# A conv and mixture-of-experts layer: banded products one product later, half of each u load earlier, the first expert's low halves on VectorE, a prefix as one scan

### What is the reference?

```python
# conv mixer
a, g = split(h @ w_pw1 + b_pw1)
u = a * sigmoid(g)
u = depthwise_conv(pad_left(u, 30), w_dw) + b_dw      # 31 taps, causal, per channel
y = silu(layer_norm(u, ln_g, ln_b)) @ w_pw2 + b_pw2
x = x + g1 * y
# experts
scores = sigmoid(h @ router_w)                         # 2048 x 16
best group of 4 experts, then the best two in it, weights normalised
rows sorted by expert: tok, sizes
gate, up = split(ragged_dot(h[tok], w_in, sizes))
y = ragged_dot(silu(gate) * up, w_out, sizes) * weight
x = x + g2 * scatter_add(tok, y)
```

### What does the change do?

In the conv stage the first four banded groups of a block stand behind the third pointwise product and not behind the second, and ScalarE's and VectorE's orders follow. `load_u` is split by rows block: the half of rows block 0 is loaded one loop pass earlier. In the routing the running sum over 16 row tiles is one scan over an expert-major copy, in place of 15 additions. The first expert's low halves (`make_lo`) are made by VectorE, behind the lists, and no longer by GpSimd.

```diff
@@ -204,12 +204,12 @@
                         sp.wait_ge(wcl_done, cz - 1)
                     sp.dma_start(wg[:, cz % 2, :, :], wtap[:, cz * FP:(cz + 1) * FP, :]).then_inc(wg_in[cz % 2], 16)
 
-                def load_u(sp, cz):
-                    for i in range(2):
-                        sp.wait_ge(u_out[i], 16 * (KD + cz + 1))
-                    if cz >= 2:
+                def load_u(sp, cz, s_b):
+
+                    if cz >= 2 and s_b == 0:
                         sp.wait_ge(v_out[cz % 2], 16 * FP * (cz // 2))
-                    for a in range(FP):
+                    sp.wait_ge(u_out[s_b], 16 * (KD + cz + 1))
+                    for a in range(TT * s_b, TT * (s_b + 1)):
                         sp.dma_start(uv[GC * a:GC * (a + 1), cz % 2, :, HC:], u_dram[cz * P:(cz + 1) * P, a, :].rearrange(
                             "(g c) n -> c g n", c=GC)).then_inc(uv_in[cz % 2], 16)
 
@@ -257,11 +257,12 @@
                         C = KD + cc
                         load_w1(sp, 2 * C + 4)
                         if cc:
-                            load_u(sp, cc - 1)
+                            load_u(sp, cc - 1, 1)
                             if cc + 1 < KD:
                                 load_wg(sp, cc + 1)
+                        load_u(sp, cc, 0)
                         load_w1(sp, 2 * C + 5)
-                    load_u(sp, KD - 1)
+                    load_u(sp, KD - 1, 1)
                     for i in range(2):
                         sp.wait_ge(v_out[i], 16 * FP * KD // 2)
 
@@ -411,10 +412,10 @@
                         C = KD + cc
                         pointwise1(pe, C, 0, 0, with_x=None if cc else 3)
                         pointwise1(pe, C, 0, 1, with_x=None if cc else 3, k0=4)
+                        pointwise1(pe, C, 1, 0)
                         if cc:
                             for g in range(4):
                                 depthwise(pe, FP * (cc - 1) + g)
-                        pointwise1(pe, C, 1, 0)
                         pointwise1(pe, C, 1, 1)
                         if cc:
                             for g in range(4, FP):
@@ -527,14 +528,17 @@
                             sigmoid(act, 2 * C)
                             u_hi(act, 4 * cz)
                             u_hi(act, 4 * cz + 1)
+                            sigmoid(act, 2 * C + 1)
+                            w1_hi(act, 2 * C + 3)
                             evict_z(act, FP * cz)
                             evict_z(act, FP * cz + 1)
                             u_hi(act, 4 * cz + 2)
                             evict_z(act, FP * cz + 2)
                             evict_z(act, FP * cz + 3)
                             u_hi(act, 4 * cz + 3)
-                        sigmoid(act, 2 * C + 1)
-                        w1_hi(act, 2 * C + 3)
+                        if cc == 0:
+                            sigmoid(act, 2 * C + 1)
+                            w1_hi(act, 2 * C + 3)
                         if cc:
                             for g in range(4, FP):
                                 evict_z(act, FP * cz + g)
@@ -676,15 +680,15 @@
                             split_taps(dve, cz)
                             for g in range(3):
                                 band(dve, FP * cz + g)
+                            glu(dve, 2 * C)
                             u_lo(dve, 4 * cz)
                             u_lo(dve, 4 * cz + 1)
-                            glu(dve, 2 * C)
+                            w1_lo(dve, 2 * C + 3)
                             band(dve, FP * cz + 3)
                             u_lo(dve, 4 * cz + 2)
                             band(dve, FP * cz + 4)
                             band(dve, FP * cz + 5)
                             u_lo(dve, 4 * cz + 3)
-                            w1_lo(dve, 2 * C + 3)
                             band(dve, FP * cz + 6)
                             glu(dve, 2 * C + 1)
                             band(dve, FP * cz + 7)
@@ -1197,8 +1201,10 @@
             e1 = mb("e1", [P, NT, E])
             e2 = mb("e2", [P, NT, E])
             both = mb("both", [P, NT, E])
-            cnt = mb("cnt", [P, NT, E])
-            off = mb("off", [P, NT, E])
+            cnt = mb("cnt", [P, E, NT])
+            off = mb("off", [P, E, NT])
+            head0 = mb("head0", [P, E, NT])
+            slot_of = mb("slot_of", [P, NT, E])
             gs = mb("gs", [P, NT, NG])
             gsel = mb("gsel", [P, NT, NG])
             tg = mb("tg", [P, NT, NG])
@@ -1368,6 +1374,8 @@
                 pool.memset(ones[:], 1.0).then_inc(mconst, 1)
                 pool.memset(zeros[:], 0.0).then_inc(mconst, 1)
                 pool.memset(onesE[:], 1.0).then_inc(mconst, 1)
+                pool.memset(head0[:, :, 0:1], 0.0).then_inc(mconst, 1)
+                pool.memset(head0[:, :, 1:NT], 1.0).then_inc(mconst, 1)
                 pool.iota(pri[:], [[-1, E]], base=E, channel_multiplier=0, allow_small_or_imprecise_dtypes=True).then_inc(mconst, 1)
                 pool.iota(thr[:], [[P, NT]], base=0, channel_multiplier=0, allow_small_or_imprecise_dtypes=True).then_inc(mconst, 1)
                 pool.iota(iota_p[:], [[1, P]], base=0, channel_multiplier=0, allow_small_or_imprecise_dtypes=True).then_inc(mconst, 1)
@@ -1378,8 +1386,6 @@
                                    pattern=[[1, P]], channel_multiplier=-1).then_inc(mconst, 1)
 
 
-                make_lo(pool, "in", 0)
-                make_lo(pool, "out", 0)
                 pool.wait_ge(lists, 1)
                 gather(pool, 0, first=True)
                 gather(pool, 1)
@@ -1462,7 +1468,7 @@
             @block.tensor
             def _(pe):
 
-                pe.wait_ge(mconst, 9)
+                pe.wait_ge(mconst, 11)
                 pe.wait_ge(both_done, 1)
                 flat = both[:].rearrange("p t e -> p (t e)")
                 pe.matmul(ps_t0[:, 0:NE], below[:], flat, start=True, stop=True)
@@ -1606,7 +1612,7 @@
                     then(dve.tensor_reduce(mx[:], t, AX_X, ALU.max))
                     then(dve.tensor_tensor(dst, t, wide, ALU.is_equal))
 
-                dve.wait_ge(mconst, 9)
+                dve.wait_ge(mconst, 11)
                 dve.wait_ge(rb_in, 16)
                 dve.wait_ge(sc_done, 1)
                 then(dve.tensor_tensor(biased[:], scores[:], rb[:].unsqueeze(1).to_broadcast([P, NT, E]), ALU.add))
@@ -1638,11 +1644,11 @@
                 then(dve.tensor_tensor(w_tok[:], w_tok[:], wsum[:].unsqueeze(1).to_broadcast([P, 2, NT]), ALU.mult))
 
                 dve.wait_ge(rank_full, 1)
-                then(dve.tensor_copy(cnt[:].rearrange("p t e -> p (t e)"), ps_t1[:, 0:NE]))
-                then(dve.memset(off[:, 0, :], 0.0))
-                for t in range(1, NT):
-                    then(dve.tensor_tensor(off[:, t, :], off[:, t - 1, :], cnt[:, t - 1, :], ALU.add))
-                then(dve.tensor_tensor(total[:], off[:, NT - 1, :], cnt[:, NT - 1, :], ALU.add))
+                then(dve.tensor_copy(cnt[:], ps_t1[:, 0:NE].rearrange("p (t e) -> p e t", e=E)))
+                flat_c, flat_o = cnt[:].rearrange("p e t -> p (e t)"), off[:].rearrange("p e t -> p (e t)")
+                then(dve.tensor_tensor_scan(flat_o, head0[:].rearrange("p e t -> p (e t)"), flat_c, 0.0, ALU.mult, ALU.add))
+                then(dve.tensor_copy(total[:], off[:, :, NT - 1]))
+                then(dve.tensor_tensor(flat_o, flat_o, flat_c, ALU.subtract))
 
                 ct = cmp_t[:, 0:E, :].rearrange("p e k -> p e k")
                 then(dve.tensor_tensor(ct[:, :, 0:NT], total[:].unsqueeze(2).to_broadcast([P, E, NT]),
@@ -1664,10 +1670,11 @@
                 then(dve.tensor_tensor(fresh_f[:, 1:MTP], texp[:, 1:MTP], texp[:, 0:MT], ALU.not_equal))
                 then(dve.tensor_copy(fresh_i[:], fresh_f[:]))
 
-                then(dve.tensor_tensor(off[:].rearrange("p t e -> p (t e)"), off[:].rearrange("p t e -> p (t e)"), ps_t0[:, 0:NE], ALU.add))
-                then(dve.tensor_tensor(off[:], off[:], base[:].unsqueeze(1).to_broadcast([P, NT, E]), ALU.add))
+                then(dve.tensor_tensor(slot_of[:], off[:].rearrange("p e t -> p t e"),
+                                       ps_t0[:, 0:NE].rearrange("p (t e) -> p t e", e=E), ALU.add))
+                then(dve.tensor_tensor(slot_of[:], slot_of[:], base[:].unsqueeze(1).to_broadcast([P, NT, E]), ALU.add))
                 for w, e in enumerate((e1, e2)):
-                    then(dve.tensor_tensor(tmp[:], e[:], off[:], ALU.mult))
+                    then(dve.tensor_tensor(tmp[:], e[:], slot_of[:], ALU.mult))
                     then(dve.tensor_reduce(slot_f[:, w, :], tmp[:], AX_X, ALU.add))
                 then(dve.tensor_copy(slot_i[:], slot_f[:]))
                 then(dve.tensor_scalar(slot_hi[:], slot_i[:], 7, None, ALU.arith_shift_right))
@@ -1685,7 +1692,9 @@
                 then(dve.tensor_tensor(pad_f[:], pad_f[:], tok_f[:], ALU.add))
                 dve.tensor_copy(row_i[:], pad_f[:]).then_inc(lists, 1)
 
```

(2 more changed lines are left out.)

### What did one profiled run look like?

The page is one execution under the profiler, slowest core; times in us unless marked ns, Lnnn a source line. Parts: engine busy times, 40 slices in busy tenths (PEclk is TensorE's granted clock), DMA queues, the critical chain, the costliest instruction groups (busy, mean ns, idle before and its releaser), DMA issues. The chain is left out here.

```text
span 1933.4 us, 25655 instructions
## 1 busy us (share of the span) xinstructions
PE 1723.7 (89%) x8081; PEld 1395.1 (72%) x8082; DVE 906.3 (47%) x1181; ACT 581.0 (30%) x807; POOL 405.2 (21%) x517
## 2 busy tenths in 40 slices
PE   6899999888898649889934799999999999999997
PEld 2577777777787427667823688788888788888886
DVE  1412115444454285354359357564557673643232
ACT  2511144222221244234130235242435551332110
POOL 0000000111112242432041122232222232222111
PEclk9999999899999869889955899999999999999999
DMA  9543433333334523333251347647566874522111
GB/s 320 201 162 118 143 136 86 80 86 80 80 75 98 152 76 113 112 125 98 98 226 67 131 168 297 219 163 264 204 238 236 296 272 170 207 93 87 60 54 33
DMA packets 140471, 286.40 MB, mean 148 GB/s; under 512 B 13904, under 2 KB 72320, under 8 KB 140416
## 3 DMA queue, kind: packets, MB, share of 16 engines
q1 hardware_dynamic: 109872, 186.02, 29.3%
q0 software_dynamic: 30544, 99.64, 14.9%
HBM read 235.27 MB, written 58.20 MB: 152 GB/s over the span
## 5 line engine op out<-in xcount | busy, mean ns | idle before, releaser
L1416 PE MATMUL bank<-wi_h,xT_h 128*128 128x512 f32 x752 | 298.8, 397 | 8.3 <-issue 6.6
L1418 PE MATMUL bank<-wi_h,xT_l 128*128 128x512 f32 x752 | 294.9, 392 | 0.0
L1417 PE MATMUL bank<-wi_l,xT_h 128*128 128x512 f32 x752 | 294.6, 392 | 0.0
L344 PE MATMUL bank<-hT_h,w_h 128*128 128x512 f32 x512 | 204.0, 398 | 0.0
L345 PE MATMUL bank<-hT_l,w_h 128*128 128x512 f32 x512 | 199.7, 390 | 0.0
L346 PE MATMUL bank<-hT_h,w_l 128*128 128x512 f32 x512 | 199.7, 390 | 0.0
L1416 PEld LDWEIGHTS bank<-wi_h,xT_h 128*128 128x128 f32 x752 | 142.2, 189 | 37.6 <-issue 9.5
L1418 PEld LDWEIGHTS bank<-wi_h,xT_l 128*128 128x128 f32 x752 | 142.1, 189 | 30.2
L1417 PEld LDWEIGHTS bank<-wi_l,xT_h 128*128 128x128 f32 x752 | 142.2, 189 | 28.4
L1416 PE MATMUL bank<-wo_h,hidT_h 128*128 128x512 f32 x376 | 151.3, 402 | 3.7 <-DVE hidT_l L1568 3.7
L1575 DVE SCALAR_TENSOR_TENSOR hid<-gate,w_slot,bank 128x512 f32<-128x512 f32 x47 | 35.1, 746 | 248.6 <-ACT gate L1504 248.6
(11 more groups left out here) (225 smaller groups left out, 3106.1 us busy)
## 6 DMA issues: line engine op xcount, KB each, us to landing
wi<-in_moe_w_in_dram SPq DMA_DIRECT2D x128, 512.0 KB, 6.2
wo<-in_moe_w_out_dram SPq DMA_DIRECT2D x64, 512.0 KB, 5.3
w1r<-in_conv_w_pw_dram SPq DMA_DIRECT2D x32, 512.0 KB, 4.1
uv<-in_w_ada_dram SPq DMA_DIRECT2D x6, 2048.0 KB, 8.5
ada<-in_w_ada_dram SPq DMA_DIRECT2D x6, 2048.0 KB, 8.9
u_scratch<-u_st POOLq DMA_DIRECT2D x32, 256.0 KB, 2.6
uv<-u_scratch SPq DMA_DIRECT2D x64, 128.0 KB, 5.2
v_scratch<-uv POOLq DMA_DIRECT2D x64, 128.0 KB, 5.1
```

The lines of the kernel that those rows point to most:

```text
L344: pe.matmul(ps, a_h, b_h, start=first, stop=False)
L1416: pe.matmul(ps, a_h, b_h, start=first, stop=False)
L1417: pe.matmul(ps, a_h, b_l, start=False, stop=False)
L1418: return pe.matmul(ps, a_l, b_h, start=False, stop=last)
```

### How fast was the old version?

| | |
|---|---|
| median of 3 runs | 1932.14 us (1931.01 to 1942.24) |
| the profiled execution's own time | 1935.1 us |
| its span | 1933.4 us |
| TensorE busy | 1723.7 us, 89% of the span |
| VectorE, ScalarE, GpSimd busy | 906.3, 581.0, 405.2 us |
| second pass of the conv stage, with banded groups | from 339 to 643 us |
| routing, from its first operation to the lists | from 992.8 to 1065.9 us |
| 24 matmuls of one pointwise product (L344 to L346) at full clock | 5.5 us (545.82 to 551.28 us) |
| waits ahead of a banded group, block by block | 4.3, 6.5, 6.5, 6.5, 6.8, none, none, 8.7 us |
| granted clock, 455 to 490 us (a block with a wait) | 0.90 |
| granted clock, 525 to 560 us (a block without one) | 1.00 |
| first tile: the rows' high half ready | 1074.3 us |

### Did it help?

New time over old: 0.9653, so faster.

The kernel now takes 1868.25 us (median, 1866.07 to 1870.88), against 1934.26 us for the one before, measured again beside it. The ratio is 0.9653, 95% interval 0.962 to 0.9687: faster by 3.5%, 66 us. The profiled execution took 1866.07 us, with a span of 1863.7 us (before: 1933.4 us), so the two traces differ by 69.7 us.

The account below looks back on a forecast made before the run. TensorE is busy 89% of the span, so time falls only where it waits or runs at half clock: 1932 - 36 (conv stage) - 22 (routing, net) = 1874 us, range 1856 to 1894.

Parts of the forecast that it names:

- The waits of the conv stage: Conv stage: five TensorE waits for u's low half, 30.6 us, fall to about 3; the last loses about 3 of 8.7.
- The forecast's way to a loss: Conv stage: new ScalarE and VectorE orders stall four banded groups per block, late low halves stall first tiles: 1945 us; chance 0.02.
- The clock of the conv stage: Conv stage: granted clock 0.90 in blocks with a wait, 1.00 without; fewer pauses give about 5 us more.
- The routing: Routing: VectorE's small operations and GpSimd's low halves hold each other up; 28 us become about 4.5, 23.5 saved.
- The scan: Routing: one scan of about 1 us replaces 15 additions of 3.1 us, 2 us saved.
- The give-back: Behind the lists: about 2 us lost to low halves on VectorE, perhaps 2 more to next expert's loads beside first gather.
- The expert stage: Experts' stage: bound by TensorE, merely moves, with no gain or loss of its own.

### Why the prediction came close, and which of its terms was mis-sized

The main cause of the measured gain of 66 us (69.7 us between the profiled executions) is that two idle times of TensorE were shortened. The conv stage ends 46.2 us earlier, because the banded groups run one product later and half of u is sent earlier. The routing is 25.4 us shorter: 23.5 us because GpSimd's work no longer runs beside VectorE's small operations, and 1.9 us because of the scan. 4.3 us were given back at the first expert tile. The forecast was 1874 us, with 36 us for the conv stage, 22 us net for the routing and nothing elsewhere; the result is 1868.25 us.

**The waits of the conv stage: right in mechanism, 4 us too small.** The forecast said that the five early waits for u's low half, 30.6 us, fall to about 3 us, since a product of 5.5 us now stands ahead of them, and that the last loses 3 of its 8.7 us. The five are gone and the last is 4.4 us: 34.9 us less waiting, where the forecast had 30.6. With the order of the banded groups put back alone, there were six waits, 21.9 us in sum, and the kernel took 1894.66 us. With the split of u's load undone alone, there were 14.7 us of waits and it took 1879.17 us. In ends of the stage: 643.1 us before, 623.5 us with the split alone, 607.7 us with the order alone, 596.9 us with both (the stage's first product started at 60.4, 61.0, 59.7 and 59.7 us). Alone they gain 19.6 and 35.4 us, together 46.2 us: they remove partly the same waits, so their gains do not add. The forecast's way to a loss, in which the new orders on ScalarE and VectorE stall the banded groups in every block, did not come about: no block but the last has a wait for u's low half. (Its 8 us in 8 blocks give 1938 us; the 7 us from there to its 1945 us had no sum behind them.)

**The clock of the conv stage: the mis-sized term.** The forecast gave about 5 us for fewer pauses. The stage ended 46.2 us earlier; 34.9 us of that are waits and 0.7 us lies ahead of its first product, which leaves 10.6 us for faster matmuls. TensorE's busy time over the whole kernel says the same: 1723.7 us before and 1713.2 us after, 10.5 us less for the same 8081 matmuls. The trace of before shows where the time went. Around one wait, in stretches of 2 us (columns: length, then busy us and count of PE, PEld, DVE, ACT and POOL, then the granted clock, the DMA share and GB/s):

```profile
422.00:424.00 2.00, 1.07 (x5) 0.56 (x3) 0.00 (x0) 0.00 (x0) 0.00 (x0) 1.00 1.06 227
...
426.00:428.00 2.00, 0.00 (x0) 0.00 (x0) 0.00 (x0) 0.00 (x0) 0.00 (x0) 0.71 0.40 66
428.00:430.00 2.00, 0.46 (x2) 0.49 (x3) 1.31 (x3) 1.15 (x2) 0.00 (x0) 0.50 0.00 0
430.00:432.00 2.00, 2.00 (x11) 2.00 (x11) 0.66 (x2) 0.00 (x0) 0.78 (x1) 0.50 0.00 0
```

And the matmuls behind it:

```profile
429.54 0.55 PE L344 MATMUL bank<-uT_h,T_h 128*128 128x256 f32 x1 [6.46 <-DVE uT_l L609]
429.89 0.42 PE L345 MATMUL bank<-uT_l,T_h 128*128 128x256 f32 x1
430.10 0.41 PE L346 MATMUL bank<-uT_h,T_l 128*128 128x256 f32 x1
...
433.70 0.28 PE L345 MATMUL bank<-uT_l,T_h 128*128 128x256 f32 x1
433.82 0.28 PE L346 MATMUL bank<-uT_h,T_l 128*128 128x256 f32 x1
```

The clock goes to 0.50 (1.2 GHz of 2.4 GHz) while TensorE stands still, and the matmuls behind the wait start 0.21 us apart instead of 0.12 us. From 429.54 to 433.70 us there are 19 of them, 4.2 us where 0.12 us apart they would take 2.3 us: 1.9 us for this wait. Read in the same way, the five waits that are gone cost 1.6 to 2.6 us each and 9.9 us together. The last block's wait cost 2.2 us before and 2.4 us after, although it was halved. The forecast read the mean clock of a block (0.90 against 1.00) and gave 5 us for all of them without a sum. In this block the clock falls short by 0.10 of 35 us, 3.5 us; about 1.4 us of that lies in the idle time, where it costs nothing, and about 2 us beside running matmuls. Five such blocks give about the measured size.

**The routing: right in mechanism and size, but uneven.** The forecast said that VectorE and GpSimd hold each other up while GpSimd makes the low halves, and that the stretch of 28 us would be 4.5 us without it. It is 4.5 us (947.11 to 951.59 us after, 995.56 to 1023.51 us before). With the low halves put back on GpSimd alone the kernel took 1888.1 us. With the second expert's loads held back until behind the routing as well, four VectorE operations in a row took 9.25 us while no DMA moved anything. They took 9.24 us with those loads beside them (DMA share 0.96), and 1.20 us in the changed kernel with the DMA engines full (share 1.02 from 945 to 951 us). So GpSimd's operations are the cause and the traffic is not. The hold is uneven: a held VectorE operation lasts up to one whole GpSimd operation, 2.3 us, while GpSimd's own eight pieces took 2343 to 2391 ns each:

```profile
L1276 POOL TENSOR_TENSOR wi_l<-wi,wi_h x8: 2343/2354/2391, 995.5 to 1011.6; 128x1024 fp32r<-128x1024 f32 x8
```

(Columns: line, engine, operation, least, median and greatest ns, first and last start.) No piece in the traces runs without such a VectorE operation at its start, so how long one takes alone is not shown. That VectorE holds GpSimd too shows in two places. Once a longer VectorE operation ran 0.33 us into a piece, and that piece took 2.53 us and not 2.34 us (with the low halves on GpSimd and the loads held back):

```profile
973.71 1.96 DVE L1613 TENSOR_TENSOR tmp<-tmp,mx 128x256 f32<-128x256 f32 x1
975.34 2.53 POOL L1286 TENSOR_TENSOR wo_l<-wo,wo_h 128x1024 fp32r<-128x1024 f32 x1
```

The other place is a copy on GpSimd in the changed kernel, which is told under the give-back. Nor is every VectorE operation held. In the same stretch of the kernel before:

```profile
1000.27 2.27 DVE L1620 TENSOR_TENSOR gs<-gs,tg 128x64 f32<-128x64 f32 x1
1002.57 0.22 DVE L1602 TENSOR_REDUCE mx<-gs 128x16 f32<-128x64 f32 x1
1002.83 2.02 DVE L1604 TENSOR_TENSOR tg<-gs,mx 128x64 f32<-128x64 f32 x1
...
1009.50 2.24 DVE L1623 TENSOR_SCALAR tg<-gsel 128x64 f32<-128x64 f32 x1
```

The reductions, with one tensor to read, run in 0.22 us between two held operations. The TENSOR_SCALAR, which also reads one tensor, was held: 2.24 us against 0.20 us in the changed kernel. The Trainium skill, page "SBUF — State Buffer", section "SBUF: two separate sides", says that VectorE and GpSimd share one pair of ports by an exclusive lock for a whole instruction, taken on VectorE's side by operations with two SBUF inputs or in a 2-port mode. The rows agree in the length of a held operation, in that every held TENSOR_TENSOR has two SBUF inputs, and in that the reductions are spared. Whether the TENSOR_SCALAR ran in such a mode, no row shows.

**The scan: right.** Forecast 2 us. The additions, from the first memset to the total, were 3.45 us (1031.00 to 1034.45), the scan, copy and subtraction are 1.39 us (959.06 to 960.45), and the rearranged addition of ranks costs 0.16 us more (0.58 against 0.42): 1.9 us net.

**The give-back: right in sum, wrong in its cause.** The forecast gave 2 us to the low halves on VectorE, which it expected to end behind the rows' high half, and perhaps 2 us to the second expert's loads beside the first gather. Measured: 4.3 us. The low halves on VectorE ended at 1001.1 us, and the first piece of the rows' high half came only behind the gather, at 1004.0 us: they cost nothing on that queue. With the second expert's loads held until the first rows had been transposed, the way from the start of `row_i` to the first expert matmul fell from 14.0 to 10.8 us, against 9.7 us before. So 3.2 us are the loads beside the gather. Of the remaining 1.1 us, 0.8 us is a small copy on GpSimd that precedes the gather. It takes 0.99 us beside VectorE's low halves, also in this run, in which no DMA moved anything at that time (share 0.00 from 991 to 993 us). It took 0.18 us before, and 0.18 us again in both runs with the low halves on GpSimd. This is the same contention in the other direction. About 0.2 us more is the low halves themselves, which here ended 0.5 us after the first piece of the rows' high half was ready (999.9 against 999.4 us). Taken in the other order the shares differ: with the low halves on GpSimd and the loads started beside the gather, the way was 13.8 us, so the loads alone cost 4.0 us.

**The expert stage: right.** It was said to move as a whole: 858.0 us before, 857.9 us after.

### What carries over to other kernels?

Price a wait of TensorE by the wait and by the matmuls behind it: look at how far apart they start. The mean clock of the stretch holds idle time as well, where a low clock costs nothing. Work handed to GpSimd because it is idle is not free while VectorE runs a chain of two-input operations; here 27.8 us of it cost 23.5 us of critical path, and the same work on VectorE, in 13.8 us behind the lists, left the expert stage at 857.9 us. And ask what a moved piece of work releases: the low halves release the next expert's loads, and those met the first gather.

### What did the runs show of the hardware that was not expected?

In these runs the short waits of TensorE left its clock alone and the longer ones did not. With u in one load, the four waits ahead of the last block's were 1.3 to 1.7 us each, the granted clock stayed at 1.00 there, and the stage ended 10.8 us later than in the changed kernel for 10.3 us of additional waits. With the order put back, 17.5 us of waits were added, one of 1.2 us and four of 3.5 to 4.4 us. The stage ended 26.6 us later, 1.3 us of it already there at its first product (61.0 against 59.7 us): 7.8 us beyond the waits, about 2 us for each of the four.

A gather by GpSimd's queue lost 3 to 4 us to weight loads that started beside it: TensorE's wait for it was 7.3 us without them, 8.2 us with them held until behind it, and 11.1 to 11.6 us with them.
